# Converting the first input-projection weight blocks on chip instead of by DRAM-to-DRAM cast DMAs

### What is the reference?

```python
mod = jnp.einsum('bd,de->be', jax.nn.silu(c), w_ada) + b_ada
sh1, sc1, ga1, sh2, sc2, ga2 = jnp.split(mod[:, None, :], 6, axis=-1)
hn = _rmsnorm(x, g_pre1) * (1.0 + sc1) + sh1
z = jnp.einsum('bld,de->ble', hn, w_in)              # 1024 x 2568
q, k, v, o, ig, fg, u = split(z)                     # 4 x 512, 4, 4, 512 columns
h, C1, n1, m1 = _mlstm_sequence(qh, kh, vh, logf, igh, C0, n0, m0)
h = _rmsnorm(h, g_head) * jax.nn.sigmoid(o)
p_out, buf1 = _pool_mixer(u, buf, pos0, w_pool, pool_scale)
mix = concat([h, p_out]) @ w_out                     # 1024 x 1024
x = x + ga1 * _rmsnorm(mix, g_post1)
hn2 = _rmsnorm(x, g_pre2) * (1.0 + sc2) + sh2
f = jnp.square(jax.nn.relu(hn2 @ w_up)) @ w_down     # 1024 x 4096, 4096 x 1024
x = x + ga2 * _rmsnorm(f, g_post2)
```

### What does the change do?

The two cast DMAs of `w_in` are gone. After the first four modulation steps a new function takes each of the three `w_in` blocks in turn: it loads the float32 block into a staging buffer (the arena, 32 KB per partition), ScalarE, VectorE and GpSimd convert two fifths, two fifths and one fifth of it into the slot, and the bf16 block is stored from the slot to `WB` for the later tiles. The first tile computes from the slots directly. `c` and its silu, which used the arena, move to the GA buffers, which are written only later. The casts of the other weights wait for the third of these stores as well. The groups of the projection now wait for the three parts of a slot.

```diff
--- before.py
+++ after.py
@@ -233,6 +233,27 @@
                   slot=f"wl{s}", reads=CASTNAME[b], writes=[f"slot{s}"])
             return view, f"slot{s}"
 
+        def load_block_cast(b):
+            s = wl["n"] % NSLOT
+            wl["n"] += 1
+            src, c0, ncol, K = WBLOCKS[b]
+            n = K * ncol
+            stg = ar32[:, 0:n]
+            P.dma("sp", lambda e: e.dma_start(out=stg.rearrange("p (k n) -> p k n", k=K),
+                                              in_=W[src][:, c0:c0 + ncol].rearrange("(k p) n -> p k n", p=128)),
+                  slot="wstg", writes=["wstage", f"slot{s}"])
+            flat = slots[s][:, 0:n]
+            a1 = (n * 2 // 5) // 8 * 8
+            a2 = 2 * a1
+            names = [f"slot{s}", f"slot{s}b", f"slot{s}c"]
+            P.op("act", lambda e: e.activation(out=flat[:, 0:a1], in_=stg[:, 0:a1], func=AF.Copy), reads=["wstage"], writes=[names[0]])
+            P.op("dve", lambda e: e.tensor_copy(out=flat[:, a1:a2], in_=stg[:, a1:a2]), reads=["wstage"], writes=[names[1]])
+            P.op("pool", lambda e: e.tensor_copy(out=flat[:, a2:n], in_=stg[:, a2:n]), reads=["wstage"], writes=[names[2]])
+            view = flat.rearrange("p (k n) -> p k n", k=K)
+            P.dma("sp", lambda e: e.dma_start(out=WB[src][:, c0:c0 + ncol].rearrange("(k p) n -> p k n", p=128), in_=view),
+                  slot=f"wbst{b}", reads=names, writes=[f"wbst{b}"])
+            return view, names
+
         P.op("pool", lambda e: e.memset(ident[:, :], 1.0), writes=["ident"])
         P.op("pool", lambda e: e.affine_select(out=ident[:, :], in_=ident[:, :], pattern=[[-1, 128]],
                                                compare_op=ALU.is_equal, fill=0.0, base=0, channel_multiplier=1),
...
@@ -270,16 +291,16 @@
-        call = ar32[0:NM, 0:1024]; sil = ar32[0:NM, 1024:2048]
+        call = GA[0][0:NM, :]; sil = GA[1][0:NM, :]
         sel16_t = sb("sel16_t", [NM, 128]); siluT_t = sb("siluT_t", [128, 8, NM])
         modt = [htok[0:NM, :]] * 2; badab = [abc[0:NM, :, :].rearrange("p h c -> p (h c)")] * 2; gvb = [tmpB[0:NM, 0:512]] * 2
         sel16 = sel16_t[:, :]
         siluT = siluT_t[:, :, :]
-        P.dma("sp", lambda e: e.dma_start(out=call, in_=c_all[:, :]), slot="c4", writes=["call"])
-        P.op("act", lambda e: e.activation(out=sil, in_=call, func=AF.Exp, scale=-1.0), reads=["call"], writes=["sil"])
-        P.op("dve", lambda e: e.tensor_scalar(out=sil, in0=sil, scalar1=1.0, scalar2=None, op0=ALU.add), reads=["sil"], writes=["sil"])
-        P.op("dve", lambda e: e.reciprocal(out=sil, in_=sil), reads=["sil"], writes=["sil"])
-        P.op("dve", lambda e: e.tensor_tensor(out=sil, in0=sil, in1=call, op=ALU.mult), reads=["sil", "call"], writes=["sil"])
+        P.dma("sp", lambda e: e.dma_start(out=call, in_=c_all[:, :]), slot="c4", writes=["GA0"])
+        P.op("act", lambda e: e.activation(out=sil, in_=call, func=AF.Exp, scale=-1.0), reads=["GA0"], writes=["GA1"])
+        P.op("dve", lambda e: e.tensor_scalar(out=sil, in0=sil, scalar1=1.0, scalar2=None, op0=ALU.add), reads=["GA1"], writes=["GA1"])
+        P.op("dve", lambda e: e.reciprocal(out=sil, in_=sil), reads=["GA1"], writes=["GA1"])
+        P.op("dve", lambda e: e.tensor_tensor(out=sil, in0=sil, in1=call, op=ALU.mult), reads=["GA1", "GA0"], writes=["GA1"])
         P.op("pool", lambda e: e.memset(sel16, 1.0), writes=["sel16"])
...
@@ -346,13 +367,12 @@
                     reads=[bk2n], writes=[f"modT{mi}"])
 
         stage(1)
-        P.dma("pool", lambda e: e.dma_start(out=WB["w_in"][:, 0:2048], in_=W["w_in"][:, 0:2048], max_dma_last_dim=2048), slot="cast_c_in0", writes=["c_in0"])
-        P.dma("pool", lambda e: e.dma_start(out=WB["w_in"][:, 2048:2568], in_=W["w_in"][:, 2048:2568], max_dma_last_dim=2048), slot="cast_c_in1", writes=["c_in1"])
         for t in range(4):
             do_mod(t)
         stage(2)
+        pref0 = [load_block_cast(0), load_block_cast(1), load_block_cast(2)]
         def cast(name, dst, src, after="adaload3"):
-            P.dma("pool", lambda e: e.dma_start(out=dst, in_=src, max_dma_last_dim=2048), slot="cast_" + name, reads=[after], writes=[name])
+            P.dma("pool", lambda e: e.dma_start(out=dst, in_=src, max_dma_last_dim=2048), slot="cast_" + name, reads=[after, "wbst2"], writes=[name])
         two = lambda ap: ap.rearrange("(a b) n -> a (b n)", b=2)
         P.dma("pool", lambda e: e.dma_start(out=wpool_b[:, :, :], in_=w_pool.rearrange("g c d -> c g d")),
               slot="castwp", writes=["wpool_b"])
@@ -361,7 +381,7 @@
         cast("c_up1", WB["w_up"][:, 2048:4096], W["w_up"][:, 2048:4096])
         cast("c_dn0", two(WB["w_down"])[0:1024, :], two(W["w_down"])[0:1024, :])
         cast("c_dn1", two(WB["w_down"])[1024:2048, :], two(W["w_down"])[1024:2048, :])
-        CASTNAME = {0: ["c_in0"], 1: ["c_in0"], 2: ["c_in1"], 3: ["c_out"], 4: ["c_up0"], 5: ["c_up0"], 6: ["c_up1"], 7: ["c_up1"],
+        CASTNAME = {0: ["wbst0"], 1: ["wbst1"], 2: ["wbst2"], 3: ["c_out"], 4: ["c_up0"], 5: ["c_up0"], 6: ["c_up1"], 7: ["c_up1"],
                     8: ["c_dn0", "c_dn1"], 9: ["c_dn0", "c_dn1"], 10: ["c_dn0", "c_dn1"], 11: ["c_dn0", "c_dn1"]}
 
 
...
@@ -475,7 +495,7 @@
-            P.op("pe", _mm, reads=[wn, rhs_name], writes=[bkn])
+            P.op("pe", _mm, reads=(list(wn) if isinstance(wn, (list, tuple)) else [wn]) + [rhs_name], writes=[bkn])
...
@@ -567,7 +587,7 @@
-        SAMPLE_ARENA = ["vb", "zs", "hist0", "hist1", "hist2", "hist3", "qTs", "wkTs", "qCs", "abcs", "n0s", "call", "sil"]
+        SAMPLE_ARENA = ["wstage", "vb", "zs", "hist0", "hist1", "hist2", "hist3", "qTs", "wkTs", "qCs", "abcs", "n0s", "call", "sil"]
...
@@ -612,7 +632,7 @@
-        pref = None
+        pref = pref0
...
@@ -648,7 +668,7 @@
-                             reads=[bkn], writes=["zs", "call", "sil"])
+                             reads=[bkn], writes=["zs", "wstage"])
...
```

More of the change, by code:

```diff
@@ L290, in _silT @@
             return ins
-        P.op("pe", _silT, reads=["sil", "ident"], writes=[bkn])
+        P.op("pe", _silT, reads=["GA1", "ident"], writes=[bkn])
         P.op("dve", lambda e: e.tensor_copy(out=siluT, in_=bk[:, 0:8 * NM].rearrange("p (k m) -> p k m", k=8)),
@@ L488, in _mm @@
                 return ins
-            P.op("pe", _mm, reads=[wn, lhs_name], writes=[bkn])
+            P.op("pe", _mm, reads=(list(wn) if isinstance(wn, (list, tuple)) else [wn]) + [lhs_name], writes=[bkn])
             return bk, bkn
```

### What does the profiler show before the change?

The page is one execution under the profiler, slowest core; times in us unless marked ns, Lnnn a source line. Parts: engine busy times, 40 slices in busy tenths (PEclk is TensorE's granted clock), DMA queues, the critical chain, the costliest instruction groups (busy, mean ns, idle before and its releaser), DMA issues.

```text
span 1633.8 us, 17827 instructions; the slowest of 8 cores (1604.6 to 1633.8 us)
## 1 busy us (share of the span) xinstructions
PE 1007.2 (62%) x5692; PEld 584.4 (36%) x5692; DVE 489.0 (30%) x864; ACT 415.3 (25%) x932; POOL 194.7 (12%) x207
## 2 busy tenths in 40 slices
PE   3237603217386798898524899942389994144995
PEld 0004201106221342783211459521145942112475
DVE  2002211545613221005542220554321055404202
ACT  0012110320023232114234341333433133314312
POOL 3010010220000021000221120013022002300200
PEclk9667856555598799899757999975799996566998
DMA  9999999804463335633501364350135530051541
GB/s 151 153 146 162 114 97 108 104 4 136 123 209 120 142 105 156 157 104 132 180 1 52 104 155 153 132 181 0 52 117 142 155 130 27 1 161 52 152 107 52
DMA packets 163657, 184.83 MB, mean 113 GB/s; under 512 B 4332, under 2 KB 115980, under 8 KB 163040
## 3 DMA queue, kind: packets, MB, share of 16 engines
q1 hardware_dynamic: 138352, 159.43, 32.1%
q0 software_dynamic: 25216, 24.27, 15.3%
HBM read 194.91 MB, written 37.63 MB: 142 GB/s over the span
## 4 chain that ended last, share of the span: by engine, by line
PE 43%; DVE 15%; issue 15%; ACT 9%; DMA 7%; another core or an unknown queue 6%; POOL 4%; DVEq 1%; SPq 0%; ACTq 0%; POOLq 0%
PE mm L486 9%; PE mm L475 9%; PE cup L486 4%; PE nump L486 4%; PE stp L486 3%; PE cup L475 3%; PE nump L475 3%; PE stp L475 3%; DMA C_s<-ysb 2%; PE mm L314 2%; ACT abc L760 2%; DMA mubc<-muscr 1%; DVE Cst L794 1%; DVE tmpA L753 1%
## 5 line engine op out<-in xcount | busy, mean ns | idle before, releaser
L475 PE MATMUL mm<-hT,slot 128*128 128x512 bf16 (+1 forms) x768 | 184.0, 397 | 60.1 <-ACT tmpA L662 39.5
L475 PEld LDWEIGHTS mm<-hT,slot 128*128 128x128 bf16 (+1 forms) x768 | 75.9, 100 | 160.8 <-issue 79.0
L922 POOL TENSOR_TENSOR arena<-tmpB 128x512 bf16<-128x512 f32 x64 | 66.6, 1040 | 536.3 <-ACT tmpB L918 526.7
L501 DVE TENSOR_TENSOR ysb<-ysb,GA 128x1024 f32<-128x1024 f32 x32 | 39.2, 1225 | 253.5 <-ACT junk L498 253.5
L486 PE MATMUL mm<-slot,arena 128*128 128x256 bf16 x896 | 102.7, 277 | 6.5 <-ACT sm L543 6.5
L922 DVE TENSOR_TENSOR arena<-tmpA 128x512 bf16<-128x512 f32 x64 | 44.3, 693 | 181.3 <-ACT tmpA L918 181.3
L486 PEld LDWEIGHTS mm<-slot,arena 128*128 128x128 bf16 x896 | 88.8, 99 | 19.1 <-issue 7.8
L314 PE MATMUL mm<-slot,siluT_t 128*17 128x512 f32 x112 | 59.6, 694 | 18.4 <-DMA slot<-w_ada 17.7
L486 PE MATMUL mm<-slot,hT 128*128 128x512 bf16 x288 | 65.1, 380 | 0.0
L475 PE MATMUL nump<-hT,slot 128*128 128x512 bf16 x232 | 59.7, 404 | 0.1
L439 PE MATMUL mm<-ident,ysb 128*128 128x128 f32 x88 | 17.2, 367 | 68.1 <-DVE ysb L431 68.1
(11 more groups left out here) (446 smaller groups left out, 1622.3 us busy)
## 6 DMA issues: line engine op xcount, KB each, us to landing
slot<-wb_up SPq DMA_DIRECT2D x16, 2048.0 KB, 10.0
slot<-wb_dn SPq DMA_DIRECT2D x16, 2048.0 KB, 9.5
slot<-w_ada SPq DMA_DIRECT2D x12, 2048.0 KB, 10.9
slot<-wb_in SPq DMA_DIRECT2D x8, 2048.0 KB, 8.5
xt<-x_p SPq DMA_DIRECT2D x16, 512.0 KB, 6.3
wb_up<-w_up POOLq DMA_DIRECT2D x2, 4096.0 KB, 133.7
wb_dn<-w_down POOLq DMA_DIRECT2D x2, 4096.0 KB, 144.1
slot<-wb_out SPq DMA_DIRECT2D x4, 2048.0 KB, 12.5
```

The costliest lines, as they stand in the source:

```text
L475: ins = e.matmul(bk[0:M, 0:c.nt], lhsT=wv[:, k, col0:col0 + M], rhs=rhs_hT[:, k, 0:c.nt], start=(k == 0), stop=(k == K - 1))
L501: P.op("dve", lambda e, j=j: e.tensor_tensor(out=c.ysb(j), in0=c.ysb(j), in1=c.GA[gi][0:Pn, :], op=ALU.mult), reads=[c.yname(j), c.ganame[ ...
L922: P.op(eng, lambda e, c=c, fb=fb, m=m, rt=rt: e.tensor_tensor(out=c.fT[:, fb * 8 + m, 0:c.nt], in0=rt[:, 0:c.nt], in1=rt[:, 0:c.nt], op=AL ...
```

### How long did it take before?

| | before |
|---|---|
| time, median of 2 | 1635.8 us (1634.7 to 1636.9) |
| the profiled execution | 1635.3 us, span of its slowest core 1633.8 us |
| spans of the 8 cores | 1604.6 to 1633.8 us |
| TensorE busy | 1007.2 us (62%) |
| VectorE / ScalarE / GpSimd busy | 489.0 / 415.3 / 194.7 us |
| software DMA queue (the casts) | 25,216 packets, 24.27 MB, 15.3% of 16 engines |
| hardware DMA queue | 138,352 packets, 159.43 MB, 32.1% of 16 engines |
| DMA engines in the first eight of 40 slices (to 327 us) | 9 tenths or more in seven, 8 tenths in the eighth |
| TensorE in the same slices, tenths | 3 2 3 7 6 0 3 2 |

### What was predicted before the run?

The prediction took DMA, through GpSimd's in-order stream, as the bound: later casts starting at 139 us instead of 110, plus 100 us, free GO at 239 us instead of 235. Net about +4 us gave 1640 us, range 1616 to 1662.

### Faster or slower?

Faster: a run takes 1.4% less time than it did.

The change makes the kernel faster by 1.4%: the ratio of its time to that of the kernel before is 0.9859, 95% interval 0.9825 to 0.9893. The medians of all runs are 1616.1 us against 1635.4 us. The ratio leaves disturbed runs out; without them the changed kernel took 1600.6 to 1617.1 us and the kernel before 1628.2 to 1636.9 us.

A forecast was written before the change was run, and what follows sets the result against it.

The forecast's parts named there:

- The bottleneck: Stage up to GpSimd's first GO product: its end is set by later casts' start plus the first w_up cast's life, 122.3 us.
- the bytes that the held issue waits for: Software queue, from the later casts' start to the first w_up landing: about 11 MB of casts, taken as 100 us.
- The rate: Software DMA queue with the engines full: 5.96 MB of casts in 56 us.
- The block loads: First tile's bf16 loads of the w_in blocks: 5 MB removed, no time given.
- The start of the casts: Later casts on GpSimd's queue, behind the staging: begin at about 139 us instead of 110.
- staging began: After four w_ada loads of 10.9 us each, with waits between them: staging can begin at about 58 us.
- The three f32 loads: Loads of w_in through the one staging buffer: 10 MB, 54 us.
- the stores: Stores of the bf16 w_in blocks, 5 MB, overlapping the loads in part: 15 us more.
- The three conversions: Split casts of the staged w_in blocks, 3,272 columns per engine: 4 us each, 12 us in all.
- the rest: Behind GO: kernel as it was, mubc and the sample stage still meeting the casts.
- The total: Whole kernel: GO free at about 239 us instead of 235, net about +4 us, 1640 us.
- the shorter wait: From the later casts' start to the first w_up landing: 100 us, where that cast's life was 122.3 us.

### Why was the prediction wrong, and what the time went by?

The main cause of the measured gain: the last cast that GpSimd issues ahead of its GO products is held until the first `w_up` cast has landed, and that now happens at 197.3 us (mean of the cores) instead of 229.1 us. The issue of the later casts starts 15.8 us later, but from there to the last issue it takes 71.4 us instead of 119.0 us. The net, 31.9 us at that issue, is what the mean core gains to the end (31.6 us, spans 1621.4 to 1589.8 us), and the slowest core, which is the time, gains 1.4%.

- **The bottleneck was named rightly.** The prediction said that the end of the stage is set by the start of the later casts plus the life of the first `w_up` cast. In the kernel before, in the changed one, and in the changed one with the block loads, a small cast or both put back, the last issue came 0.3 or 0.4 us after that landing on every core. With that issue moved behind GO, the kernel before and the changed kernel reached the next step, the store of the gate maxima, at 207.9 and 207.3 us, and took 0.9823 and 0.9828 of the time before: the change's own gain was gone from the time.

- **The failed step: the bytes that the held issue waits for.** The prediction read 11 MB of casts between the two issues in the kernel before, held that nearly as many had still to pass, divided by the rate of 5.96 MB in 56 us, and took 100 us. The rate was right: the changed kernel moved 8.44 MB in 86.1 us on its slowest core and 6.99 MB in 67 us on core 0, 0.098 and 0.104 MB per us against 0.106. The bytes were not: 7.26 MB in the mean, not 11. The casts that had to land, `w_out` and the first `w_up`, write 6.3 MB. In the kernel before, another 4.2 MB of the casts issued behind them had moved meanwhile, and the prediction counted them as a fixed load. They had moved because one of the sixteen parts of the first `w_up` cast ended 28.4 us after the fifteenth; in the changed kernel that lag is 3.2 us. The late part comes from the `w_in` casts ahead of it, but not by their bytes: at the `w_out` issue 5.25 of the 5.39 MB cast before it had moved. What was left lay, on two cores exactly, on a single DMA engine: 160 packets, the whole share of one engine, an estimate of 24 us at 106 packets per us over 16 engines, where these cores have lags of 25.9 and 29.6 us. Without the `w_in` casts the lag was absent, also with the block loads put back (2.5 us). Why one engine was behind is open.

- **The block loads came out about right, without a term of their own.** The prediction listed the 5 MB of first-tile loads as removed and gave no time for them. But its rate was read from 180 to 236 us, where these loads had ended (29 packets of the hardware queue), and by that rate the 11.23 MB take 106 us instead of the measured 123.7 us. So 18 us for the loads are contained in the choice of the stretch. Put back alone they made the interval 17.6 us longer (71.4 to 89.0 us), and beside a small cast put back as well 19.6 us (92.9 to 112.5 us), with the time up from 0.9937 to 1.0091 of the kernel before. By the Trainium skill, "DMA: Bandwidth & Descriptors", section "Queues, rings and completion order", each DMA engine alternates packet by packet between the queues that have work for it, so loads issued by SyncE take turns with the casts. The trace agrees: while the loads ran, the two queues moved 1,251 packets each in 20 us.

- **What the 47.6 us consist of.** The block loads are 17.6 us of it, shown by a run. The smaller lag of the last part is 25.2 us, read from the traces and not taken away by a run of its own. The remaining 4.8 us are not explained. A run that put 1 MB of casts back ahead of the others made the interval 21.5 us longer, and together with the loads 41.1 us; that it comes near 47.6 us is chance, as that cast adds bytes to all engines (lag 1.8 us), where the kernel before had only 0.14 MB left, mostly on one.

- **The start of the casts was set too late.** On the slowest core staging began at 54.5 us where 58 us were said. The three f32 loads were given 54 us and the stores 15 us more; the loads took 15.4, 21.6 and 14.8 us, 51.8 us in all, stores beside them included, and the last store 7.0 us. The three conversions took 3.3, 3.3 and 1.7 us by GpSimd's part, the longest, where 12 us were said. The casts began at 123.9 us on the slowest core and at 126.2 us in the mean, not at 139 us.

- **One core stood for eight.** The terms were read on the slowest core, where the interval was 123.7 us; the cores ranged from 113.0 to 124.5 us before the change and from 64.4 to 86.1 us after it. The slowest core of the changed kernel is the one with the 86.1 us, and the one with the largest lag of the last part, 14.3 us.

- **What was said of the rest held.** Behind GO the kernel kept its pace: the gain at the store of the first tile's gate maxima, 31.8 us, is still 30.2 us at that of the fourth tile. The casts meet the sample mixer only a little: they end at 322.7 us in the mean, the mixer's first state load is issued at 317.3 us and takes 7.9 us, where it took 3.1 us before the change. With the last cast issued at 270.5 us instead, in the kernel before, the casts ended at 340.6 us, the first state load at 312.0 us took 19.0 us, and 14 of the 37 us won at the gates were lost again.

- **The total.** The sum gave 239 us for the release of GO and +4 us. GO came at 199.2 us in the mean, 211.6 us on the slowest core. Against the mean core the start was 13 us too late and the interval 29 us too long, and both errors went the same way, so what looked like a balance of +29 us for the later start and -23 us for the shorter wait was +16 and -48 us.

### What carries over to other kernels?

Where an engine that also computes issues DMAs, look for an issue that waits, find what landed just before it, and price a change by that transfer's life. Count the bytes that stand ahead of the landing (here 6.4 MB), not all that pass until then (10.6 MB): where the second number is much larger, as here, one part of the transfer may be late while work behind it goes along. Before a run puts work back to rebuild an earlier state, check in that state's trace how much of the work was there. Keep ahead of such an issue only what must be there, both in its own queue and from other queues, and place the issue behind the engine's computations where the transfer is not needed soon, but check what it then runs beside. Read such a stage on all cores before summing it on one.

### What did the runs show of the hardware?

A small cast was dear in the queue: the extra 1 MB with rows of 520 columns cost 21.5 us of interval, where 1 MB at the rate of the large casts (5.96 MB in 56 us) is 10 us. The time goes rather with the packets: in the interval the software queue moved 9,736 packets with the extra cast and 7,028 in the changed kernel beside it (means of the cores), 105 and 98 packets per us. The extra cast moves in packets of 520 bytes, the large ones in packets of 1,024 bytes.

GpSimd's issue of a cast was held until an earlier cast had landed, twice in the kernel before: the first `w_down` issue came 0.3 or 0.4 us after the landing of the small `w_in` cast on every core, the last issue 0.3 or 0.4 us after that of the first `w_up` cast. How much may be under way before an issue is held was not measured.

Loading one 4 MB block of float32 into SBUF from SyncE took 15.4 us with the DMA engines free, and its conversion in three parts 3.3 us. The DRAM cast of the same block writes 2.1 MB; at the 0.106 MB per us of the cast queue that is an estimate of 20 us with the engines full. By the Trainium skill, "DMA: Bandwidth & Descriptors", section "SWDGE vs HWDGE vs iDMA", a cast inside a DMA has to be issued from GpSimd; the runs agree in so far as all casting DMAs here are on GpSimd's queue, and none tried another engine.
